# Two transformer blocks with expert layers: the softmax's exponential after 14 rounds of expert tiles instead of 11, the transposes after 14 instead of 13

**Profiler page.** One profiled execution on the slowest core, in us unless ns is written; L12 is line 12 of the kernel. 1 busy time (PEld: TensorE's weight loads), 2 busy tenths in 40 slices (PEclk: granted clock), 3 DMA queues, 4 the chain that ended last, 5 costly groups with the idle time before them and its releaser, 6 DMA issues.

```text
span 2124.5 us, 41447 instructions
## 1 busy us (share of the span) xinstructions
PE 2065.5 (97%) x15404; PEld 1889.2 (89%) x15404; DVE 1242.6 (58%) x2018; ACT 994.2 (47%) x1264; POOL 1449.1 (68%) x592
## 2 busy tenths in 40 slices
PE   8999999999999999999998989999999999999998
PEld 8998999999999977778878979999999997777886
DVE  3147349961555699953335624996155569995333
ACT  5466544444444444444455564444444444444444
POOL 6656758998777777754445635899877777775442
PEclk9999999999999999999999989999999999999999
DMA  6433435455444454455554323545544444445553
GB/s 258 157 119 114 165 132 176 161 185 186 165 166 165 164 172 168 168 178 187 187 197 177 111 78 130 178 161 186 183 167 164 168 163 170 171 168 178 188 187 129
DMA packets 95828, 352.01 MB, mean 166 GB/s; under 512 B 11024, under 2 KB 11280, under 8 KB 95376
## 3 DMA queue, kind: packets, MB, share of 16 engines
q1 hardware_dynamic: 94752, 345.92, 47.7%
q10 hardware_dynamic: 1008, 5.13, 0.6%
HBM read 349.96 MB, written 1.05 MB: 165 GB/s over the span
## 4 chain that ended last, share of the span: by engine, by line
PE 89%; POOL 4%; DVE 2%; ACT 2%; issue 2%; DMA 0%; SPq 0%; POOLq 0%; ACTq 0%; DVEq 0%
PE ps L544 27%; PE ps L545 27%; PE ps L546 27%; POOL wlo L488 4%; PE ps L791 3%; PE ps L513 1%; PE ps L717 1%; PE ps L779 1%; DVE act L1397 0%; DMA ring<-in_weights 0%; PE ps L611 0%; DVE slo L1561 0%; ACT whi L905 0%; ACT whi L1071 0%; PE ps L692 0%
## 5 line engine op out<-in xcount | busy, mean ns | idle before, releaser
L488 POOL TENSOR_TENSOR wlo<-ring,whi 128x1024 fp32r<-128x1024 f32 x588 | 1448.9, 2471 | 656.0 <-ACT whi L1071 465.6
L1071 ACT ACTIVATE whi<-ring 128x1024 fp32r<-128x1024 f32 x536 | 566.4, 1060 | 844.9 <-PE ps L546 824.8
L544 PE MATMUL ps<-hhi,whi 128*128 128x256 f32 x2432 | 697.0, 287 | 6.7 <-POOL wlo L488 6.1
L545 PE MATMUL ps<-hlo,whi 128*128 128x256 f32 x2432 | 689.0, 283 | 0.0
L546 PE MATMUL ps<-hhi,wlo 128*128 128x256 f32 x2432 | 688.9, 283 | 0.0
L544 PEld LDWEIGHTS ps<-hhi,whi 128*128 128x128 f32 x2432 | 467.5, 192 | 8.3 <-POOL wlo L488 5.2
L545 PEld LDWEIGHTS ps<-hlo,whi 128*128 128x128 f32 x2432 | 467.7, 192 | 0.0
L546 PEld LDWEIGHTS ps<-hhi,wlo 128*128 128x128 f32 x2432 | 467.3, 192 | 0.0
L544 PE MATMUL ps<-whi,shi 128*128 128x512 f32 x1024 | 411.5, 402 | 2.9 <-DVE slo L1561 2.9
L545 PE MATMUL ps<-wlo,shi 128*128 128x512 f32 x1024 | 406.1, 397 | 0.0
L546 PE MATMUL ps<-whi,slo 128*128 128x512 f32 x1024 | 405.8, 396 | 0.0
(11 more groups left out here) (241 smaller groups left out, 2034.6 us busy)
## 6 DMA issues: line engine op xcount, KB each, us to landing
ring<-in_weights SPq DMA_DIRECT2D x652, 512.0 KB, 3.2
act<-in_const SPq DMA_DIRECT2D x1, 2752.0 KB, 14.0
act<-in_const ACTq DMA_DIRECT2D x1, 2372.0 KB, 9.4
xres<-in_x SPq DMA_DIRECT2D x2, 512.0 KB, 4.2
act<-in_keys ACTq DMA_DIRECT2D x1, 1024.0 KB, 12.8
out<-act ACTq DMA_DIRECT2D x2, 512.0 KB, 2.6
act<-in_fgain ACTq DMA_DIRECT2D x1, 512.0 KB, 3.5
act<-in_keys SPq DMA_DIRECT2D x1, 128.0 KB, 13.8
```

The lines of the kernel that those rows point to most:

```text
L488: pool.tensor_tensor(wlo[:, j, :], ring[:, j, :], whi[:, j, :].bitcast(F32), ALU.subtract)\
L544: pe.matmul(dst, wide[0], narrow[0], start=start, stop=False, skip_group_check=True)
L545: pe.matmul(dst, wide[0], narrow[1], start=False, stop=False, skip_group_check=True)
L1071: eng.activation(whi[:, j, :], ring[:, j, :], ACT.Copy).then_inc(hi_ready[j], 1)
```

**Timings so far.**

| | us |
|---|---|
| median of 3 runs | 2123.13 |
| lowest, highest | 2121.82, 2126.28 |
| the profiled execution's own time | 2126.28 |
| its span, first to last instruction | 2124.5 |
| busy: TensorE (matmul) | 2065.5 (97%) |
| busy: GpSimd | 1449.1 (68%) |
| busy: VectorE | 1242.6 (58%) |
| busy: ScalarE | 994.2 (47%) |
| mean granted clock of TensorE | 0.989 |

**Computes.**

```python
def block(xb):
    q = (xb @ w_q).reshape(B, T, PEER_HEADS, 2, PEER_DKEY // 2)
    s1 = jnp.einsum('bthd,nd->bthn', q[..., 0, :], k1)
    s2 = jnp.einsum('bthd,nd->bthn', q[..., 1, :], k2)
    v1, i1 = lax.top_k(s1, PEER_TOPK)
    v2, i2 = lax.top_k(s2, PEER_TOPK)
...
    top_s, pos = lax.top_k(cand_s, PEER_TOPK)
    idx = jnp.take_along_axis(cand_i, pos, axis=-1)
    g = jax.nn.softmax(top_s, axis=-1)
    u_sel = jnp.take(u_tab, idx, axis=0)
    h = jnp.einsum('bthkd,btd->bthk', u_sel, xb)
    a = (jax.nn.gelu(h.astype(jnp.float32)) * g).astype(xb.dtype)
    return jnp.einsum('bthk,bthkd->btd', a, jnp.take(v_tab, idx, axis=0))
```

**Patch.** ScalarE's loop over rounds is interrupted for the exponential after round 13 (14 rounds) instead of after round 10, and TensorE's loop is interrupted for the transposes after round 13 instead of after round 12. Both places now have the same constant. The instructions, their number and their operands are the same, and both expert layers run through this code.

```diff
 HALF_ROUND = ROUNDS // 2
-U_EXP, U_MID = 11, 13
+U_MID = 14
 LATE_SCORES = 20480
...
                 gelu = ACT.Gelu_apprx_tanh if b == 0 else ACT.Gelu
                 eng.preload_act_table(gelu)
-                with eng.Fori(0, U_EXP) as k:
+                with eng.Fori(0, U_MID) as k:
                     u_round(k)
                 eng.wait_ge(n["sums_ready"], 1)
                 eng.activation(esel[:, :, 2, :, :].rearrange("p t h k -> p t (h k)"),
                                esel[:, :, 2, :, :].rearrange("p t h k -> p t (h k)"), ACT.Exp).then_inc(n["exp_ready"], 1)
                 eng.preload_act_table(gelu)
-                with eng.Fori(U_EXP, ROUNDS - 1) as k:
+                with eng.Fori(U_MID, ROUNDS - 1) as k:
                     u_round(k)
```

**After the run.** Run time went up by 0.67%.

| | before | after |
|---|---|---|
| median, us | 2122.48 (4 runs) | 2136.23 (4 runs) |
| lowest to highest | 2120.27 to 2126.28 | 2132.89 to 2138.45 |
| profiled execution's own time | 2126.28 | 2133.01 |
| its span | 2124.5 | 2131.2 |
| mean granted clock in it | 0.989 | 0.992 |

The change made the kernel 13.75 us slower: ratio 1.0067, 95% interval 1.0055 to 1.0081. The prediction was 2137.3 us in a range of 2132 to 2143. The table's medians are of four executions each. So the loss is known to some 2 or 3 us only, and the profiled execution, with 2133.01 us, is one of the shortest of its kernel.

The account below looks back on a forecast made before the run. The prediction took TensorE to bound the stretch that the change touches. Two layers of 5.1 us idle plus 2.0 us of slow clock made 14.2 us, so 2137.3 us, range 2132 to 2143, with 0.95 for slower.

Parts of the forecast that it names:

- The chain's length: In each expert layer, exponential through VectorE's scaling lies open: 4.92 us, about 5.1 us of idle TensorE with its wake-up.
- The lower clock: Behind each new gap, clock at 0.50 until 9.1 us after the stop; about 4.0 us of work loses 2.0 us.
- No slack behind the gap: Nothing behind the gap has slack: TensorE's waits for split weights and gated activations are 6.1 and 2.9 us in all.
- the way to no slowdown: Behind the gap, clock stays up and head start removes 9.0 us of waits: 1.2 us left, 2124.3 us; same: 0.03.
- The sum: Over both expert layers, idle TensorE plus slow clock: 2 x (5.1 + 2.0) = 14.2 us, giving 2137.3 us.

**Why the prediction was right.**

The main cause of the 13.75 us: with the exponential and the transposes behind the same round, TensorE has no work between the moment that it frees ScalarE and the moment that it needs the scaled gates, so a chain that used to run behind two rounds of matmuls lies open, once in each expert layer. The profile shows a wait of 4.90 us for VectorE's scaling in each, and by the starts of the same matmuls the two stretches cost 6.53 and 6.59 us, 13.12 us in all. The runs tell it from its rivals. With the exponential put back after 11 rounds and the transposes left after 14 the kernel took 2122.62 us, the time before within its interval (ratio 0.9997 to 1.0016). With both after 13 rounds it took 2136.4 us with the same wait of 4.90 us. With the exponential after 13 and the transposes after 14 it took 2122.0 us and nothing was waited for.

- *The chain's length.* The prediction read 4.92 us off the old trace, where the chain was hidden, from ScalarE's release to the end of VectorE's scaling, and said about 5.1 us of lost time with the wake-up. With the gap filled by other matmuls, so that the clock stayed up, each gap cost 5.12 us. The chain itself was a little shorter open than hidden, 4.80 us (500.85 to 505.65): a small VectorE instruction on the sums took 0.17 us in place of 0.28, and the other parts (split, gelu, table load, exponential, sums, scaling) took the same time. The rest of the 5.12 us lies at the two ends, where TensorE's stream breaks off and starts again. On the table load, the Trainium skill, ScalarE: Activation LUTs, section "What ACT_TABLE_LOAD costs", gives 1283 ns, and the trace agrees with 1.28 us. The same section adds a drain of about 1380 ns to each switch. By that, as an estimate, the gap would be longer by 1.38 us. Here the load begins at 502.41, when gelu's instruction has just ended (501.82 and 0.58 us), and the exponential starts at 503.71, 0.02 us after the load ends, so the measurement decides against it in this place.
- *The lower clock.* The prediction said that TensorE's clock would fall to 0.50 in each gap, stay there until 9.1 us after the stop as it had behind another gap, and that the last 4.0 us of this, spent at half speed, would lose 2.0 us. It did fall, and cost less in the profiled execution: the first low stretch ended 8.0 us after the stop, TensorE worked at 0.50 for 3.14 and 3.25 us, and the gaps cost 1.41 and 1.47 us more than with the gap filled. Against this execution the term was too large, 4.0 us in the sum against 2.9. With the exponential and the transposes both after 13 rounds, TensorE worked at 0.50 for 5.63 and 4.65 us and the gaps cost 7.63 and 7.19 us, 2.51 and 2.07 us above 5.12. So 2.0 us lies among the costs that do occur; that it was near is in part luck, since one earlier gap was all that it was read from. The Trainium skill, TensorE: Matmul & The Clock Gate, section "HAM oscillation — how this bites in real kernels", says that waits of TensorE between bursts of matmuls, there for DMA, put the array back on its lower clock; the traces agree, with 0.50 behind all four gaps of 4.90 us and 1.00 through the two that were filled.
- *No slack behind the gap.* The prediction said that the other engines' head start would not be paid back. TensorE's waits for split weights stayed at 6.1 us and for gated activations at 2.9 us, and no matmul behind a gap made up any of its lag except where the clock differed: from the end of the low stretch behind the first gap to 1115 us the lag stayed between 2.96 and 2.99 us. This also answers the way to no slowdown that the prediction named, in which the clock stays up and the head start is paid back: with the gaps filled the clock stayed up, and each still cost 5.12 us.
- *The sum.* 14.2 us were forecast and 13.75 us measured, 2137.3 us against 2136.23 us. The two gaps of the profiled execution make 13.12 us of it. Over 29 executions after and 21 before, the medians lie 16.3 us apart (2137.64 and 2121.37 us). No trace of one of the longer executions was kept, so which stretches make up the difference stays open; longer stretches of low clock behind the gaps, as with both after 13 rounds, are the likely part, and their mean granted clock was lower (0.986 in 18 of the 29, 0.992 in the profiled one).

**What to carry to other kernels.**

When a result is made on one engine and used on another, count the work that the user has between the last thing the maker waits for and the use. The chain through the other engines is hidden when this work lasts longer, here 11.5 us of matmuls for one round against 4.8 to 4.9 us of chain: zero rounds cost 13.75 us in two layers, while one round was as good as two or three (2122.0 us with one, 2122.62 us with three). Nothing between zero and 11.5 us was run. Read the length of a hidden chain off the old trace before a boundary is moved, and add for TensorE the work that runs at the lower clock after it stood idle.

**What the runs showed of the hardware beyond that.**

- The fall of the clock behind a gap differs between executions of the same work. A gap of 2.9 us ahead of the norm of the first expert layer was followed by 6.4 us at 0.50 in the kernel before, and by none in the changed one, whose work up to there is the same. Over the 29 executions of the changed kernel the mean granted clock lay between 0.986 and 0.992 and the time between 2132.89 and 2140.60 us. One trace therefore gives the loss behind a gap only to within some microseconds: two profiled spans differed by 6.7 us where the medians differed by 13.75. The Trainium skill, TensorE: Matmul & The Clock Gate, "Part 1: The HAM clock gate (the "warmup" mystery)", says that the number of matmuls that run at the lower clock when a kernel starts varies from run to run of one kernel; here it is the stretch behind a gap that varies, as the numbers above show.
- The six transposes took 1.54 us at the low clock behind a gap, and 0.82 us in a stream at full clock, so the low clock slows them too.
